# Turned tokens, fp32 convolution and query tiles, moved sums and loads, and an end by halves

### What is the reference?

```python
h_lat = rms_norm(x_lat, g_pre_mix) * (1.0 + sc1) + sh1        # h_ctx likewise, with the context's modulation
p_lat = h_lat @ w_in                                           # 1024 -> conv 2x512, q, k, v 512 each
conv = silu(layer_norm(depthwise31(a * sigmoid(gate)) + conv_b))
na   = neighbourhood_attention(q, k, v, k_ctx, v_ctx, rpb)     # 8 heads of 64
x_lat = x_lat + gt1 * rms_norm(concatenate([conv, na]) @ w_out, g_post_mix)
h = rms_norm(x_lat, g_pre_ffn) * (1.0 + sc2) + sh2
# PEER: per token and head, 16 of 128 x 128 experts by product keys
act = gelu(einsum("nd,nhkd->nhk", h, u_emb[idx]))
f = einsum("nhk,nhkd->nd", g * act, v_emb[idx])
x_lat = x_lat + gt2 * rms_norm(f, g_post_ffn)
```

### Which lines change?

- The host lays the tokens out turned, channels on partitions, in two halves of 416 tokens with the core's own tokens and their convolution edges first. The transposes on TensorE are gone. Squares are summed over channels by matmuls with ones, and the inverse root is a row of 416 values for each half.
- The eight convolution tiles and the four query tiles are multiplied in fp32 from the raw weights; only the key and value tiles are split. Six slots hold raw weights at the start.
- Four of the token tiles' high parts are made on ScalarE. Nine `add_mod` sums stand among the taps instead of behind them; one follows the first pair of probabilities.
- The mean and variance of the convolution stand later on TensorE. Loads of `w_out` come ahead of other rows, those of the first query weights of PEER behind them.
- The last two picks are batches of their own, the weights of a batch are made right after its last product, and the last norm and output go by halves.

```diff
-SPAN0 = OWN0 - PAD
+SPAN0 = 0
+OWN0 = PAD
+FIRST = KEYS // 2
...
-        groups = [(0, 3 * P), (3 * P, KEYS - 3 * P)]
-        turns = [(g, k) for g in range(2) for k in range(KD)]
+        groups = [(0, 0, SPAN), (0, SPAN, FIRST), (1, 0, KEYS - FIRST)]
+        turns = [(g, k) for g in range(3) for k in range(KD)]
+        HI_ON_ACT = [KD + k for k in range(1, KD, 2)]
...
-        tiles += [("k", c) for c in range(CA - 1)] + [("v", 0), ("k", CA - 1)]
-        tiles += [("v", i) for i in range(1, KD // 2)] + [("q", c) for c in range(CA)]
-        ringed = [t for t in tiles if t[0] != "v"]
+        tiles += [("q", c) for c in range(CA)]
+        PLAIN = len(tiles)
+        tiles += [("k", c) for c in range(CA - 1)] + [("v", c) for c in range(KD // 2 - 1)]
+        tiles += [("k", CA - 1), ("v", KD // 2 - 1)]
+        ringed = [t for t in tiles[PLAIN:] if t[0] != "v"]
         KEY_HALF = KEYS // 2
-        pieces = [(kind, c, SPAN0, SPAN) for kind, c in tiles[:NCONV]]
-        pieces += [("k", c, h * KEY_HALF, KEY_HALF) for c in range(CA) for h in range(2)]
-        for t in range(CA):
-            pieces += [("v", t, 0, D_NA), ("q", t, OWN0, OWN)]
-        pieces += [("v", t, 0, D_NA) for t in range(CA, TT)]
-        SCORED_AFTER = CA
+        pieces = [(kind, c, SPAN0, SPAN) for kind, c in tiles[:NCONV]] + [("q", c, OWN0, OWN) for c in range(CA)]
+        K_ORDER = [(0, 0), (1, 0), (2, 0), (0, 1), (1, 1), (3, 0), (2, 1), (3, 1)]
+        pieces += [("k", c, h * KEY_HALF, KEY_HALF) for c, h in K_ORDER]
+        pieces += [("v", t, 0, D_NA) for t in range(TT)]
...
-        TURNS_AFTER = {1: (8, 9), 2: (10, 11), 3: (12, 13), 4: (14, 15)}
-        LO_AT_TAP = {3: 10, 5: 11, 7: 12, 10: 13, 12: 14, 14: 15, 17: 16, 20: 17, 26: 18}
-        TAKE_AT = {0: (3,), 1: (4,), 2: (5,), 3: (6,), 4: (7,), 5: (8,), 6: (9,), 7: (10,), 8: (11,), 10: (12,), 11: (13,),
-                   12: (14, 15), 13: (16,), 14: (17,), 16: (18,), 18: (19,)}
-        MODS_BEFORE_CENTRED = 2
+        MODULATE_AT = {1: (8, 9, 10), 2: (11, 12, 13), 3: (14, 15), 10: (16, 17, 18), 11: (19, 20, 21), 12: (22, 23)}
+        COPY_LATER_AT, ROOT_LATER_AT = 5, 6
+        LO_AT_TAP = {1: 15, 3: 16, 5: 17, 6: 18, 9: 19}
+        TAKE_AT = {10: (12,), 11: (13,), 12: (14,), 14: (15, 16, 17), 16: (18,), 17: (19,)}
+        MOD_AT_TAP = {7: 0, 9: 1, 11: 2, 13: 3, 16: 4, 19: 5, 22: 6, 25: 7, 28: 8}
         NADA = 2 * KD
-        EARLY = KD + 1
+        EARLY = len(MOD_AT_TAP)
+        MOD_IN_PAIR = 1
+        LATE = EARLY + 1 + MOD_IN_PAIR * (PAIRS - 1) + 1
...
-        BATCHES = NPICK // BATCH
+        BATCHES = NPICK // BATCH + 1
+        def picks(b):
+            if b >= BATCHES - 2:
+                return range(NPICK - BATCHES + b, NPICK - BATCHES + b + 1)
+            return range(b * BATCH, (b + 1) * BATCH)
+        last_picks = {picks(b)[-1]: b for b in range(BATCHES)}
...
+            for i in range(4):
+                load_tokens(i)
...
-            for i in range(14, 18):
-                load_tile(i)
-            sp.wait_ge(tr_mm, len(turns))
-            for h in range(HEADS):
-                sp.dma_start(bias[h], io["bias"][h]).then_inc(bias_in[h], 16)
-            load_tile(18)
-            sp.dma_start(x_own[:], io["xs"][OWN0:OWN0 + OWN, :]).then_inc(own_in, 16)
-            sp.dma_start(g_post2[:], io["g_rows"][2]).then_inc(own_in, 16)
-            load_tile(19)
-            for m in range(ADAS, EARLY + ADAS):
-                load_mod(m)
             sp.wait_ge(piece_mm, len(pieces))
+            def load_out(i):
+                sp.dma_start(w_out[:, 2 * i:2 * i + 2], io["w_out"][2 * i * P:(2 * i + 2) * P, :]
+                             .rearrange("(k p) n -> p k n", p=P)).then_inc(wout_in[i], 16)
+            for i in range(KD // 2):
+                load_out(i)
+                if i == 1:
+                    load_mod(ADAS + EARLY)
             for r in range(2):
                 sp.dma_start(g_rows[:, r], io["g_rows"][r]).then_inc(grow_in, 16)
-            for k in range(0, KD, 2):
-                sp.dma_start(w_out[:, k:k + 2], io["w_out"][k * P:(k + 2) * P, :].rearrange("(k p) n -> p k n", p=P))\
-                  .then_inc(wout_in[k // 2], 16)
-            for m in range(EARLY + ADAS, NADA):
+            def load_wq(h):
+                sp.dma_start(wq[h], io["wq_t"][h]).then_inc(wq_in[h], 16)
+            load_wq(0)
+            load_mod(ADAS + EARLY + 1)
+            load_wq(1)
+            load_wq(2)
+            for m in range(ADAS + EARLY + 2, NADA):
                 load_mod(m)
-            sp.dma_start(wq[0], io["wq_t"][0]).then_inc(wq_in[0], 16)
             sp.wait_ge(biased, HEADS)
             sp.dma_start(keys_sb, io["keys_t"]).then_inc(keys_in, 16)
-            for h in range(1, PH):
-                if h == 4:
-                    sp.wait_ge(out_mm, HEADS)
-                sp.dma_start(wq[h], io["wq_t"][h]).then_inc(wq_in[h], 16)
+            load_wq(3)
+            load_wq(4)
+            sp.wait_ge(out_mm, HEADS)
+            for h in range(5, PH):
...
+            for k in range(KD):
+                pe.wait_ge(squared, k + 1)
+                nc.tensor.matmul(bank(TOTAL_BANK)[:, 0:FIRST], ones[:], temp[:, k % TEMPS, 0:FIRST], start=(k == 0),
+                                 stop=(k == KD - 1)).then_inc(total_mm, 1)
...
+            def later_groups():
+                pe.wait_ge(later_squared, KD)
+                for r in range(2):
+                    for j in range(4):
+                        last = nc.tensor.matmul(bank(TOTAL_BANK)[32 * j:32 * j + 32, 0:FIRST], ones[:, 0:32],
+                                                later_sq[:, 4 * r + j, :], start=(r == 0), stop=(r == 1))
+                last.then_inc(later_mm, 1)
+            def later_total():
+                pe.wait_ge(later_out, 1)
+                nc.tensor.matmul(bank(TOTAL_BANK)[:, 0:FIRST], mean_w[:], rstd_rows[1], start=True,
+                                 stop=True).then_inc(later_mm, 1)
...
-            for n in range(KD):
-                turn(n)
-            for i in range(NCONV):
-                if i == 0:
-                    pe.wait_ge(h_lo, KD)
+            def project_plain(tile_range):
+                for i in tile_range:
+                    wait_tile(pe, i)
+                    if last_in_bank(i) is not None:
+                        wait_read(pe, last_in_bank(i))
+                for k in range(KD):
+                    if 0 in tile_range:
+                        pe.wait_ge(modulated, k + 1)
+                    for i in tile_range:
+                        c0, width = pieces[i][2:]
+                        last = nc.tensor.matmul(bank(bank_of[i])[:, 0:width], raw_of(i)[:, k * P:(k + 1) * P],
+                                                x_t[0][:, k, c0:c0 + width], start=(k == 0), stop=(k == KD - 1))
+                        if k == KD - 1:
+                            last.then_inc(piece_mm, 1)
+            project_plain(range(2))
+            for i in range(2, PLAIN):
+                project_plain(range(i, i + 1))
+                if i == COPY_LATER_AT - 1:
+                    later_groups()
+                if i == ROOT_LATER_AT - 1:
+                    later_total()
+            for n in range(PLAIN, PLAIN + 2 * CA):
+                i = tiles.index(pieces[n][:2])
                 wait_split(pe, i)
-                project(i, 1, i, SPAN)
-                for n in TURNS_AFTER.get(i, ()):
-                    turn(n)
-            pe.wait_ge(h_lo, len(turns))
-            for c in range(CA):
-                i = tiles.index(("k", c))
-                wait_split(pe, i)
-                project(number[("k", c, 0)], 2, i, KEY_HALF)
+                pe.wait_ge(h_lo, (1 if pieces[n][2] == 0 else 2) * KD)
+                project(n, 1, i, KEY_HALF)
...
-                if t == 1:
-                    pe.wait_ge(conv_done, CC)
-                    mean_of(conv, 0, mean_mm)
-                if t == 3:
-                    pe.wait_ge(sq_done, 1)
-                    mean_of(conv_sq, OWN, var_mm)
...
             project_v(CA)
             scores(0)
+            pe.wait_ge(conv_done, CC)
+            mean_of(conv, 0, mean_mm)
             project_v(CA + 1)
+            pe.wait_ge(sq_done, 1)
+            mean_of(conv_sq, OWN, var_mm)
             scores(1)
...
+            def copy_later():
+                act.wait_ge(later_mm, 1)
+                nc.scalar.copy(rstd_rows[1], bank(TOTAL_BANK)[:, 0:FIRST]).then_inc(later_out, 1)
+            def root_later():
+                act.wait_ge(later_mm, 2)
+                nc.scalar.activation(rstd_rows[1], bank(TOTAL_BANK)[:, 0:FIRST], ACT.Sqrt, bias=eps[:, 0:1],
+                                     scale=float(D_CONV) / (32 * D)).then_inc(std_done, 1)
...
+            act.wait_ge(f_half, 1)
+            nc.scalar.activation(prod[:, 0:HALF], bank(F_BANKS), ACT.Square, accum_out=ssq[:, TT + 2:TT + 3]).then_inc(f_ssq, 1)
             act.wait_ge(f_mm, NPICK)
```

(179 more changed lines are left out.)

134 lines of the change are left out of this document (60 added, 74 removed).

### What does the profiler show before the change?

The page is one execution under the profiler, slowest core; times in us unless marked ns, Lnnn a source line. Parts: engine busy times, 40 slices in busy tenths (PEclk is TensorE's granted clock), DMA queues, the critical chain, the costliest instruction groups (busy, mean ns, idle before and its releaser), DMA issues.

```text
span 633.7 us, 5895 instructions; the slowest of 8 cores (628.2 to 633.7 us)
## 1 busy us (share of the span) xinstructions
PE 466.1 (74%) x1838; PEld 231.1 (36%) x1844; DVE 371.8 (59%) x989; ACT 169.5 (27%) x399; POOL 124.9 (20%) x139
## 2 busy tenths in 40 slices
PE   2468899998998656686767778768767667676774
PEld 0027655553554632242333334324322222222221
DVE  0059899986887865655545655555555554343443
ACT  1168542234524211311311311221131131111112
POOL 2000000000000332223322322233232323233200
PEclk9997999999999879898999988789888898889788
DMA  8993988496969899999999999999999999999991
GB/s 234 341 312 103 311 287 231 158 293 235 337 221 315 319 302 337 345 338 337 328 336 344 339 342 340 322 344 335 342 337 343 335 341 338 330 344 336 340 337 39
DMA packets 30433, 192.46 MB, mean 304 GB/s; under 512 B 3329, under 2 KB 3585, under 8 KB 9793
## 3 DMA queue, kind: packets, MB, share of 16 engines
q0 software_dynamic: 18432, 134.23, 62.5%
q1 hardware_dynamic: 11970, 57.86, 27.8%
HBM read 191.55 MB, written 0.52 MB: 303 GB/s over the span
## 4 chain that ended last, share of the span: by engine, by line
DMA 58%; DVE 17%; PE 13%; issue 6%; ACT 2%; SPq 2%; POOL 1%; DVEq 0%
DMA wide_reg<-in_peer_uv,idx 23%; DMA ada_reg<-in_peer_uv,idx 19%; DMA macc<-in_peer_uv,idx 9%; PE ps L786 8%; DMA wide_reg<-in_w_in_t 5%; DVE conv_reg L1138 5%; DVE macc L1124 4%; PE ps L577 2%; DMA ada_reg<-in_w_ada 2%; DVE wide_reg L1065 2%; DVE wide_reg L1087 1%; PE ps L673 1%; ACT conv_reg L986 1%; SPq L469 1%; SPq L477 1%
## 5 line engine op out<-in xcount | busy, mean ns | idle before, releaser
L1435 DVE CUSTOM_DVE_ANT_0 wide_reg<-wide_reg,ps 128x1024 f32<-128x1024 f32 x63 | 76.9, 1221 | 94.9 <-DMA wide_reg<-in_peer_uv,idx 94.9
L1041 POOL DMA_INDIRECT ada_reg<-in_peer_uv,idx x52 | 48.9, 941 | 320.7 <-DVE idx L1375 210.8
L1435 DVE CUSTOM_DVE_ANT_0 wide_reg<-ada_reg,ps 128x1024 f32<-128x1024 f32 x52 | 63.5, 1221 | 76.8 <-DMA ada_reg<-in_peer_uv,idx 76.8
L786 PE MATMUL ps<-wide_reg 128*128 128x512 f32 x132 | 67.2, 653 | 19.0 <-ACT wide_reg L986 19.0
L786 PE MATMUL ps<-ada_reg,conv_reg 128*128 128x512 f32 x112 | 58.7, 673 | 29.8 <-ACT conv_reg L986 29.8
L1041 POOL DMA_INDIRECT wide_reg<-in_peer_uv,idx x63 | 59.4, 944 | 104.8 <-PE ps L786 103.3
L786 PE MATMUL ps<-wide_reg,conv_reg 128*128 128x512 f32 x120 | 60.7, 649 | 18.7 <-ACT conv_reg L986 18.7
L786 PE MATMUL ps<-ada_reg,wide_reg 128*128 128x512 f32 x96 | 50.9, 678 | 21.4 <-ACT wide_reg L986 21.4
L577 PE MATMUL ps<-wide_reg 128*128 128x158 bf16 (+2 forms) x480 | 57.1, 282 | 6.1 <-DVE wide_reg L1087 4.2
L992 ACT ACTIVATE conv_reg<-conv_reg 128x2 f32<-128x2 f32 x64 | 13.0, 203 | 144.4 <-DVE conv_reg L1435 144.4
L786 PEld LDWEIGHTS ps<-wide_reg 128*128 128x128 f32 x132 | 27.0, 211 | 60.1 <-issue 31.2
(11 more groups left out here) (186 smaller groups left out, 547.5 us busy)
## 6 DMA issues: line engine op xcount, KB each, us to landing
ada_reg<-in_w_ada SPq DMA_DIRECT2D x20, 1024.0 KB, 8.8
wide_reg<-in_w_in_t SPq DMA_DIRECT2D x20, 512.0 KB, 6.7
wide_reg<-in_w_out SPq DMA_DIRECT2D x4, 1024.0 KB, 13.6
qkv_reg<-in_wq_t SPq DMA_DIRECT2D x4, 1024.0 KB, 25.4
slab_reg<-in_xs SPq DMA_DIRECT2D x6, 512.0 KB, 22.6
qkv_reg<-in_w_ada SPq DMA_DIRECT2D x3, 1024.0 KB, 21.9
slab_reg<-in_wq_t SPq DMA_DIRECT2D x3, 1024.0 KB, 17.1
slab_reg<-in_bias SPq DMA_DIRECT2D x5, 288.0 KB, 7.4
```

The costliest lines, as they stand in the source:

```text
L786: last = nc.tensor.matmul(bank(F_BANKS + h), diag[n % DIAGS], uv_buf[n % PAIR_BUFS][:, D + h * HALF:D + (h + 1) * HALF], start=(n == 0), s ...
L1041: pool.indirect_dma_start(uv_buf[n % PAIR_BUFS], None, io["peer_uv"], bass.IndirectOffsetOnAxis(ap=idx[:, n:n + 1], axis=0)).then_inc(uv_i ...
L1435: nc.vector.tensor_tensor_reduce(prod, uv_buf[n % PAIR_BUFS][:, 0:D], banks(Y_BANKS), 1.0, 0.0, ALU.mult, ALU.add, dots[:, n:n + 1]).then_ ...
```

### What were the times without the change?

| | |
|---|---|
| median of 3 runs | 636.41 us |
| the profiled execution | 635.52 us |
| its span, slowest core (core 2) | 633.7 us |
| the other cores | 628.2 to 632.6 us |
| VectorE busy | 371.8 us, 59% |
| TensorE busy | 466.1 us, 74% |
| ScalarE busy | 169.5 us, 27% |
| DMA | 192.46 MB, mean 304 GB/s |
| 230 to 600 us: DMA share | 0.99, 338 GB/s |

### Did it help?

The edit cost 3.2% of the run time.

The kernel took 656.8 us (median of 4 runs, 655.8 to 658.9) against 636.7 us for the kernel before (4 runs): 1.032 times as long, 95% interval 1.030 to 1.034. The profiled execution took 655.82 us; its slowest core is core 4.

The account below looks back on a forecast made before the run. VectorE was taken to set the pace over the first 146 us, DMA the gathers behind. Kernel before plus later gather minus gain at the end: 636.4 + 2.5 - 3.7 = 635.2 us; predicted 635.0, 8 in 10 between 629.5 and 640.0.

Parts of the forecast that it names:

- VectorE sets the pace where the change acts: First 146 us of 634: VectorE runs the taps from 75.8 to 119.0 us and reaches the attention scores at 146.2.
- TensorE pays little, about 2.4 us for a convolution tile: Convolution tiles on TensorE: eight fp32 products cost about 2.4 us, going by sixteen of 128 columns in 4.1 us.
- Roundings gone, squares, row products and a reciprocal added: On VectorE: twelve of twenty roundings removed, 14.6 us; added squares 3.8, row multiplications about 1, reciprocal about 2.9 us.
- Waits put the start of the taps at 84 us: Before the taps, VectorE idles to about 48 us for the first tile, then some 7 us more for two gates.
- The first gather 0 to 5 us later: Behind attention: earlier mean moves transposes about 2 us back, a sum adds about 1; say 2.5 us later.
- The end gains 3.7 us: Kernel's end: last matmuls finish about 2 us sooner without queued picks, the square and steps behind halved; about 3.7 us gained.
- The strongest way to the other side: Waits for gates and the late token half add up, not overlap: taps start near 89 us, kernel ends near 640.

### Why was the prediction wrong?

The main cause of the slowdown is TensorE's clock. With the convolution and query tiles in fp32, the granted clock is 0.81 on all eight cores from about 52 to 212 us, where it was 1.00, and that makes TensorE the engine that sets the time there. With the twelve tiles made in bf16, each product four times over so that TensorE was busy as long, the clock was 1.00 again over the key and value products: the kernel took 648.1 us instead of 656.8, and 638.6 us when the mean of the convolution was also made later on TensorE, 1.0019 times the kernel before (0.9999 to 1.0038). With that mean made later and two loads of modulation rows put back ahead of query weights, it took 656.0 us with the tiles left in fp32 and 637.5 and 637.9 us with them in bf16: in one and the same order the fp32 tiles cost 18 us.

Point by point:

- *VectorE sets the pace where the change acts.* True of the kernel before, not of the one after. The chain of waits runs through 312 key and value products on TensorE, 73.98 us where the durations of the kernel before, at the full clock, add up to 60.8 us. The scores start at 155.5 us instead of the foreseen 146; behind the taps VectorE waits 5.8 us for TensorE.
- *TensorE pays little, about 2.4 us for a convolution tile.* This is the step that failed. The tile's own price was right: one took 2.81 us at 0.81, and 2.41 us in the kernel before with its convolution tiles made in fp32, where the clock stayed at 1.00. What failed is that the durations of all the other matmuls were carried over from a profile at 1.00: the bf16 key products stayed the same in number and shape, and the mean of one rose from 339 to 395 ns. A change of TensorE's work is not local while its clock depends on that work.
- *Roundings gone, squares, row products and a reciprocal added.* Right in their sizes: eight roundings left of twenty, eight squares 4.1 us (3.8 foreseen), the row products of the later tokens 4.1 us where 2.7 us stood (about 1 us more foreseen), the reciprocal 2.75 us (2.9).
- *Waits put the start of the taps at 84 us.* It was 89.7, and 87.7 to 88.2 in the kernels with bf16 tiles. The waits for the third and fourth gate were 4.2 and 3.0 us, as foreseen (some 7); what was left out are waits behind the late tokens, where ScalarE casts, modulates and rounds in one row: VectorE stood 1.7 us for it twice. The taps themselves, with the nine sums, took 59.4 us, as foreseen (59).
- *The first gather 0 to 5 us later.* It went out 23.9 us later. With the tiles in bf16 it was 12.8 us later, with the mean moved as well 6.1 us. So the order of the work, taken alone, costs more than was forecast, mainly because the mean stands ahead of two value pieces on TensorE: a wait for the last taps (6.4 us with bf16 tiles), a piece begun at the 1.2 GHz level behind it (6.65 us instead of 5.35), and the loads of the output weights after that. At 0.81 this wait does not show, as TensorE is still busy when the taps end, and making the mean later, with the loads put back, gave 0.8 us; the two limits lie behind one another.
- *The end gains 3.7 us.* Right: 13.6 us from the last dot product to the end became 9.9.

The strongest way to the other side was named as waits that add up: taps from near 89 us and a time near 640 us. The taps did start at 89.7 us, but the time was 656.8 us, and 638.6 us with the taps from 87.9 us, the clock back and the mean made later. The clock was not among the rivals, though the trace of the kernel before shows it move (0.71 in 50 to 60 us, a mean of 0.50 and 1.00); the 0.81 it does not show.

What is shown: fp32 tiles in this place bring the 0.81, bf16 tiles that keep TensorE busy as long do not, and the time follows. What is not shown: why. The kernel before with its eight convolution tiles made of fp32 products over token data kept its clock at 1.00 from 60 to 190 us and took 639.1 us, so the number format alone is not enough; and as the bf16 products repeat the same operands four times, format and operands are not told apart.

### What carries over to other kernels?

Before TensorE's work is moved or changed in format, look at the granted clock of the stretches around it, and price the change once with the matmuls behind it at the present clock and once at a lower one; with eight cores at work the lower one can cost more than the change can save. When a limit is taken away and less comes back than its share, read the next wait in the same trace: here 8.7 us came back with bf16 tiles alone and 18 us with one more change of order. The norm and output by halves, with the last picks as batches of their own, shortened the last stretch of the trace by 3.7 us; it was not run alone.

### What did the runs show of the hardware?

- A granted clock of 0.81, between the full 2.4 GHz and the 1.2 GHz level, on all eight cores at once, from about 52 to 212 us, with only short falls to 0.50 behind idle time. It began about 10 us into the fp32 tiles and stayed through more than 70 us of bf16 products that ran at 1.00 in the kernel before. It came when the clock had been 0.50 from 23 to 46 us, and as well on the seven cores where it had been 1.00 all the way, with seven of the eight early products that sum the squares left out.
- Eight cores with dense bf16 products did not bring it: in the kernel before, TensorE was busy 39.7 of 40 us in 98 to 138 us at 1.00. The rule of the Trainium skill's "TensorE: Matmul & The Clock Gate", section "Seeing it yourself", that dense matmuls on three cores of a die are enough, does not hold for this stretch: the measurement decides, and dense work alone was not enough. That it depends on the data, as the same section says, fits these runs but was not isolated by them.
- Behind an idle gap of 6.4 us on TensorE the granted clock was 0.50, and the 24 products that followed took 6.65 us instead of 5.35 us.
- VectorE's reciprocal took 954 ns for 128 columns and 2747 ns for 416, about 6.2 ns for each further column, while a product of two tiles of 416 columns takes about 0.6 us.
